# Splitting the step from mixer output to expert gathers by 128 tokens, with query blocks between the expert groups

## The chip, the cores and the metric

The kernel runs on one core of a Trainium2 chip. The metric is the device time of one execution in microseconds: the median of several. The profile comes from one execution that the hardware profiler recorded; its span runs from the first to the last instruction.

## What is computed

Two layers of feed-forward and mixing (until about 1704 us) and then a "second block" on 256 tokens of 1024 channels. Only the end of that block matters here: the output projection `w_out`, a norm, and PEER, which picks for each token and each of 8 heads 16 experts out of 128 x 128 and adds up their v rows.

```python
def rms_norm(x, g):
    y = x * lax.rsqrt(jnp.mean(x * x, axis=-1, keepdims=True) + EPS)
    return y * g

x = x + merged @ w_out                      # merged: gated sum of two branches
h2 = rms_norm(x, norm2_g)
x = x + peer(h2, peer_w_q, sub_keys, expert_u, expert_v)
return rms_norm(x, final_norm_g)

def peer(h, w_q, sub_keys, expert_u, expert_v):      # per 128 tokens
    q = (h @ w_q).reshape(tb, 8, 2, 128)
    scores = einsum("thpc,hpnc->thpn", q, sub_keys)
    s_top, i_top = top_k(scores, 16)
    cand = s_top[:, :, 0, :, None] + s_top[:, :, 1, None, :]
    best, pos = top_k(cand.reshape(tb, 8, 256), 16)
    idx = ...                                        # i_top by pos, 128 * first + second
    gate = softmax(best)
    act = gelu(einsum("tkd,td->tk", expert_u[idx], h))
    return einsum("tk,tkd->td", gate * act, expert_v[idx])
```

A row norm's factor (one number per token) does not change which scores are largest, and it can be multiplied in at the softmax and at the Gelu, where queries and dots are linear in h2.

## The kernel before

Each engine has one program in order, written by hand; semaphores (`S....at(...)`) join them. Weights come in blocks of 256 columns, 1 MB, over SyncE's queue into a ring of six slots (`sync_load`): a block is loaded when block minus six has been used. A product of one block with all 256 tokens is 32 records of TensorE (L337 for `w_branch`, `w_out`, `w_q`).

The order around the change: the branch products and w_out on TensorE, VectorE adding each w_out block to the residual (L2175); the turns of the sub-keys (L2207); the norm before PEER ("norm2", L617 to L663); then 8 blocks of queries one after the other (L337), each with a copy to SBUF (ScalarE L447), the scores against the sub-keys (TensorE L2241), and their copy (L2249). Blocks 0 and 1 also turn half of h into rows by token (L2222). VectorE's `vector_choose` makes a choice: the 16 best of each 128 scores, the 16 best of the 256 pair sums, and a decode of their places into expert numbers (L2326 to L2344); ScalarE's Exp (L2358) and VectorE's `vector_gate` make the softmax.

The expert phase has 32 groups: 16 pairs of 128 tokens and head, two groups of 8 experts each. GpSimd (`pool_rows`, L2379) issues 512 gathers by index, each of 128 rows of 4 KB (one expert row per token, 524 KB), in the order U0 U1 V0 U2 V1 U3 V2 and so on, U being 8 gathers from the u table and V 8 from the v table. A gathered tile goes to a home in SBUF, 12 homes for u and 17 for v; row r takes home r modulo 12 (or 17) and waits until the row before it in this home was used: by VectorE's dot (L2388) for u, by TensorE's weighted sum for v. For group i VectorE does 8 dots with pieces of a later choice between them, ScalarE Gelu (L2416), VectorE weighs (`vector_weigh`), ScalarE makes 8 diagonal matrices (L2425), and TensorE adds 8 v rows (L2439, four records per row). A last norm over rows ends the kernel (L2513 to L2528).

## Time and profile before

| | us |
|---|---|
| median of three runs | 2725.33 (2725.09 to 2726.52) |
| span of the profiled execution | 2723.1 |
| TensorE busy | 2531.1 (93%) |
| VectorE busy | 1616.2 (59%) |
| ScalarE busy | 964.1 (35%) |
| GpSimd busy | 822.8 (30%) |
| gathers (q0), of all DMA traffic | 268.47 of 557.36 MB |

A busy TensorE over the whole span says little about the last quarter, in which it adds v rows as they land. The page's share of busy time is an average over stages with different limits; the rows further down are taken from the last 800 us alone. A row of the timeline gives start, duration, engine, line, operation and what the engine waited for; several records on end are merged with xcount.

### The profile page before, as it was taken

What the parts mean: (1) busy time and instruction counts of PE and PEld (TensorE: products, weight loads), DVE (VectorE), ACT (ScalarE), POOL (GpSimd) and SP (SyncE); (2) the same over time, 40 slices, a digit from 0 to 9 for tenths busy, and PEclk for the clock granted to TensorE, in tenths of its full rate; (3) what the DMA queues carried; (4) which work ended last, traced back from release to release, by engine and by line L of the source; (5) the groups of instructions that cost most, each with busy time, mean ns of one, the idle gap of its engine ahead of it and who ended that gap; (6) DMA issues with size and microseconds to landing.
All of it is one profiled execution on the core that took longest, in us unless ns stands there. A gap on an engine that the chain in (4) does not pass through costs nothing.

```text
span 2723.1 us, 37712 instructions
## 1 busy us (share of the span) xinstructions
PE 2531.1 (93%) x15542; PEld 2127.1 (78%) x15542; DVE 1616.2 (59%) x3087; ACT 964.1 (35%) x1549; POOL 822.8 (30%) x683
## 2 busy tenths in 40 slices
PE   7999999999999999999999999999999877877777
PEld 7998998989999998998989998888786333333333
DVE  6557894535556557894635555343438676676653
ACT  5444553514444444553413431352213122122111
POOL 1005871000000005871000000000007777777773
PEclk9999999999999999999999999999899888889889
...
GB/s 212 188 171 122 186 175 113 18 82 140 186 186 140 186 176 124 185 167 111 29 80 140 186 186 139 132 136 112 74 160 407 409 409 409 409 410 409 409 410 263
DMA packets 324732, 557.36 MB, mean 205 GB/s; under 512 B 16200, under 2 KB 245586, under 8 KB 324562
## 3 DMA queue, kind: packets, MB, share of 16 engines
...
q0 software_dynamic: 73728, 268.47, 24.8%
...
q14 instruction: 46, 0.38, 0.0%
HBM read 553.85 MB, written 1.05 MB: 204 GB/s over the span
## 4 chain that ended last, share of the span: by engine, by line
PE 71%; DMA 12%; DVE 9%; POOL 3%; issue 2%; ACT 1%; SPq 0%; DVEq 0%; POOLq 0%
PE bank L337 15%; PE bank L406 9%; PE bank L407 9%; PE bank L408 9%; PE bank L2439 5%; DMA weights<-in_peer_v,gdn_conv 4%; DMA proj<-in_peer_v,gdn_conv 3%; DMA proj<-in_peer_u,gdn_conv 3%; PE banks_to L407 3%; PE banks_to L406 3%; PE banks_to L408 3%; DVE banks_to L966 3%; PE banks_to L1159 2%; POOL proj L2379 2%; PE banks_to L337 2%; DVE gdn_conv L1051 2%
## 5 line engine op out<-in xcount | busy, mean ns | idle before, releaser
L406 PE MATMUL bank<-operand_hi,weights_high 128*128 128x256 f32 x2432 | 687.5, 283 | 3.7 <-DVE operand_lo L763 2.1
L407 PE MATMUL bank<-operand_lo,weights_high 128*128 128x256 f32 x2432 | 682.6, 281 | 0.0
L408 PE MATMUL bank<-operand_hi,weights_low 128*128 128x256 f32 x2432 | 682.0, 280 | 0.0
L406 PEld LDWEIGHTS bank<-operand_hi,weights_high 128*128 128x128 f32 x2432 | 458.8, 189 | 7.2 <-issue 3.7
L407 PEld LDWEIGHTS bank<-operand_lo,weights_high 128*128 128x128 f32 x2432 | 460.1, 189 | 0.2
L408 PEld LDWEIGHTS bank<-operand_hi,weights_low 128*128 128x128 f32 x2432 | 459.5, 189 | 0.0
L384 POOL TENSOR_TENSOR weights_low<-weights,weights_high 128x1024 fp32r<-128x1024 f32 x128 | 309.9, 2460 | 458.9 <-ACT weights_high L347 458.6
L347 ACT CAST weights_high<-weights 128x1024 fp32r<-128x1024 f32 x392 | 386.0, 1043 | 74.5 <-DMA weights<-in_ffn_w_in 74.5
L398 DVE TENSOR_TENSOR weights_low<-weights,weights_high 128x1024 fp32r<-128x1024 f32 x264 | 308.3, 1222 | 91.9 <-ACT weights_high L347 91.9
L2439 PE MATMUL bank<-proj,residual 128*128 128x512 f32 x484 | 241.7, 658 | 61.6 <-DMA proj<-in_peer_v,gdn_conv 60.1
L2439 PE MATMUL bank<-weights,residual 128*128 128x512 f32 x480 | 238.3, 655 | 63.5 <-DMA weights<-in_peer_v,gdn_conv 63.5
L2388 DVE CUSTOM_DVE_ANT_0 proj<-proj,banks_to 128x1024 f32<-128x1024 f32 x172 | 206.2, 1212 | 142.6 <-DMA proj<-in_peer_u,gdn_conv 137.3
L697 POOL TENSOR_TENSOR residual<-residual,branch 128x512 f32<-128x512 f32 x12 | 15.2, 1269 | 853.9 <-DVE branch L640 853.9
L2439 PEld LDWEIGHTS bank<-proj,residual 128*128 128x128 f32 x484 | 101.2, 213 | 199.3 <-issue 193.9
L337 PE MATMUL bank<-operand,weights 128*128 128x256 f32 x1152 | 254.9, 382 | 1.1 <-DVE operand L640 1.1
L2439 PEld LDWEIGHTS bank<-weights,residual 128*128 128x128 f32 x480 | 100.1, 212 | 198.8 <-issue 197.4
L337 PEld LDWEIGHTS bank<-operand,weights 128*128 128x128 f32 x1152 | 220.1, 192 | 32.1 <-issue 1.3
L406 PE MATMUL banks_to<-ffn_gated_hi,weights_high 128*128 128x256 f32 x704 | 198.8, 282 | 8.9 <-DVE ffn_gated_lo L852 8.9
L408 PE MATMUL banks_to<-ffn_gated_hi,weights_low 128*128 128x256 f32 x704 | 198.4, 282 | 0.0
L407 PE MATMUL banks_to<-ffn_gated_lo,weights_high 128*128 128x256 f32 x704 | 198.4, 282 | 0.0
L2379 POOL DMA_INDIRECT proj<-in_peer_u,gdn_conv x172 | 162.1, 942 | 108.4 <-DVE gdn_conv L2344 49.2
L966 DVE SCALAR_TENSOR_TENSOR banks_to<-proj,cnv_dw_cols,banks_to 128x254 f32<-128x254 f32 (+28 forms) x464 | 181.5, 483 | 0.0
...
## 6 DMA issues: line engine op xcount, KB each, us to landing
...
```

The lines of the kernel that those rows point to most:

```text
L337: ins = t.matmul(out, raw[:, k, q * P:(q + 1) * P], x[:, k, :], start=(k == 0), stop=(k == KT - 1))
L347: S.high.by(X.scalar.copy(halves(high)[q], halves(m.raw[b % SLOTS])[q]), b, q)
L384: S.rest.by(X.gpsimd.tensor_tensor(halves(m.low[b % SLOTS])[q], halves(m.raw[b % SLOTS])[q], halves(mix_high(m, l, i))[q].bitcast(F32), AL ...
L398: S.low.by(X.vector.tensor_tensor(halves(m.low[b % SLOTS])[q], halves(m.raw[b % SLOTS])[q], halves(ffn_high(m, stage, i))[q].bitcast(F32), ...
L406: t.matmul(out, w_hi, x_hi, start=start, stop=False, skip_group_check=skip)
L407: t.matmul(out, w_hi, x_lo, start=False, stop=False, skip_group_check=skip)
L408: return t.matmul(out, w_lo, x_hi, start=False, stop=stop, skip_group_check=skip)
L966: ins = v.scalar_tensor_tensor(out=acc(c)[:, s:NT], in0=glu(c)[:, 0:NT - s], scalar=weight(k, c), in1=acc(c)[:, s:NT], op0=ALU.mult, op1=A ...
L1051: S.tap.by(X.vector.scalar_tensor_tensor(out=m.conv[:, c, s:NT], in0=m.two(b % BANKS)[:, q, 0:NT - s], scalar=m.layer[l].gdn_w[:, 24 * k + ...
L2379: landed[r % len(homes)].by(X.gpsimd.indirect_dma_start(out=home, out_offset=None, in_=table, in_offset=at), r)
L2388: S.dotted.by(X.vector.tensor_tensor_reduce(out=u, in0=u, in1=K.h_tok[:, n // HEADS, :], scale=1.0, scalar=0.0, op0=ALU.mult, op1=ALU.add, ...
L2439: ins = t.matmul(m.bank[2 * half + c][:, :], K.diag[p][:, s, :], K.v[r % len(K.v)][0][:, c * 512:c * 512 + 512], start=(i % HALF == 0 and ...
```

## The change

1. The second block's w_out is done for tokens 0 to 127 first, block by block, with VectorE's residual add and ScalarE's gain for the same half; the queries of head 0 for these tokens follow in chunks of two of their eight k tiles, between the w_out blocks. Scores of heads 0 and 1 for the first half stay in PSUM, where VectorE reads them. The first choice decodes its first 8 places before it finds the other 8, and GpSimd's U0 waits for these 8 alone.
2. Then half a block of queries 1, turns of h, w_out for tokens 128 to 255, and what depends on it. VectorE's two residual adds of that half (`vector_out_late`) stand behind dots 3 and 7 of group 0.
3. norm2 goes: h is x times the gain; ScalarE squares the rows of x by token (`token_sum`), VectorE and ScalarE make the factor `K.r`, and Exp and Gelu take it as their scale.
4. Queries 3 to 7 with their scores go between the expert groups 0 to 4 on TensorE. w_q blocks 2 to 7 are loaded early, past the ring, into tiles that are free by then; the sub-keys' load and turns stand ahead of branch_m.
5. The first 64 rows (groups 0 to 7) of u and of v use only 8 homes each; after that row r takes home (r - 56) modulo 12 (or 17).

```diff
+    @staticmethod
+    def home(homes, r):
+        return r % ROWS_EARLY if r < ROWS_SWITCH else (r - ROWS_SWITCH + ROWS_EARLY) % len(homes)
...
+    for i in range(4):
+        sync_load(X, m, S, first["branch_l", 2] + i, columns(io["w_branch_lru_2"], 0, i * 256))
+    sync_load(X, m, S, first["sub_keys", 2], io["peer_sub_keys_2"][0].rearrange("h s n c -> n (h s) c"), keys_slot(m))
+    X.sp.wait_ge(*S.tap.at("mlc", 3, KT - 1))
+    X.sp.wait_ge(*S.used.at(first["mlstm", 2]))
+    sync_query(X, m, S, K, io, 2)
+    X.sp.wait_ge(*S.lru_dve.at("y"))
+    sync_query(X, m, S, K, io, 3)
+    sync_query(X, m, S, K, io, 4)
+    for name, w in (("branch_m", "w_branch_mlstm_2"), ("w_out", "w_out_2")):
+        for i in range(4):
             sync_load(X, m, S, first[name, 2] + i, columns(io[w], 0, i * 256))
-
-
-def tensor_block_two(X, m, S):
+            if (name, i) == ("w_out", 0):
+                X.sp.wait_ge(*S.used.at(first["branch_l", 2] + 3))
+                sync_query(X, m, S, K, io, 5)
+            if (name, i) == ("w_out", 1):
+                X.sp.wait_ge(*S.branch_pool.at(3))
+                sync_query(X, m, S, K, io, 6)
+                X.sp.wait_ge(*S.mlstm_dve.at("y", 3))
+                sync_query(X, m, S, K, io, 7)
+
+
+def sync_query(X, m, S, K, io, j):
+    S.query_in[j].by(X.sync.dma_start(K.w_q[j][:, :, :], columns(io["peer_w_q_2"], 0, j * 256)), j)
```

The new products and their order on TensorE:

```diff
+def tensor_out_half(X, m, S, b, half, out):
...
+    block = RING.first["w_out", 2] + b
...
+    for q in range(2):
+        for k in range(KT):
...
+            ins = X.tensor.matmul(out[:, q * P:(q + 1) * P], raw[:, k, q * P:(q + 1) * P], m.y[:, k, half * P:(half + 1) * P],
+                                  start=(k == 0), stop=(k == KT - 1))
+    if half:
+        S.used.by(ins, block)
+    else:
+        S.half_pe.by(ins, "out", b)
...
+
+def tensor_first_query(X, m, S, K, c):
+
+    X.pe.wait_ge(*S.gained.at(0, c))
+    for q in range(2):
+        for k in (2 * c, 2 * c + 1):
+            ins = X.tensor.matmul(m.bank[4 + q][:, 0:P], K.w_q[0][:, k, q * P:(q + 1) * P], m.operand[:, k, 0:P],
+                                  start=(k == 0), stop=(k == KT - 1))
...
+
+def tensor_query(X, m, S, K, j):
+
+    bank = 2
+    X.bank_free(bank)
+    X.pe.wait_ge(*S.query_in[j].at(j))
+    for q in range(2):
+        for k in range(KT):
+            ins = X.tensor.matmul(m.bank[bank][:, q * NT:(q + 1) * NT], K.w_q[j][:, k, q * P:(q + 1) * P], m.operand[:, k, :],
+                                  start=(k == 0), stop=(k == KT - 1))
+    S.used.by(ins, RING.first["peer_q", 2] + j)
...
+
+def tensor_later_scores(X, m, S, K, h):
+
+    X.bank_free(3)
+    X.pe.wait_ge(*S.out_act.at(RING.first["peer_q", 2] + h, 1))
+    for half in range(1 if h < 2 else 0, 2):
+        ins = tensor_half_scores(X, m, S, K, h, half, m.four(3)[:, 2 * half:2 * half + 2, :])
     S.score_pe.by(ins, "scores", h)
...
+def tensor_entry(X, m, S, K):
...
+    for b in range(4):
+        X.bank_free(b)
+        tensor_out_half(X, m, S, b, 0, m.bank[b])
+        X.free[b] = [S.half_x.at(0, b)]
...
+        else:
+            tensor_first_query(X, m, S, K, b - 1)
+    tensor_first_query(X, m, S, K, 3)
+    X.free[4], X.free[5] = [S.out_act.at(first, 0)], [S.half_x.at("query")]
+    w.wait_ge(*S.score_act.at("keys", 3))
+    X.bank_free(6)
+    w.wait_ge(*S.out_act.at(first, 0))
+    w.wait_ge(*S.half_x.at("query"))
+    S.score_pe.by(tensor_half_scores(X, m, S, K, 0, 0, K.first_scores[0]), "first_scores", 0)
...
+    w.wait_ge(*S.loaded[(first + 1) % SLOTS].at(first + 1))
+    tensor_query_half(X, m, S, K, 1, 0, 7)
+    for n in (0, 1):
+        tensor_turn_quarter(X, m, S, "h", m.operand, n, 4 + n)
...
+    S.score_pe.by(tensor_half_scores(X, m, S, K, 1, 0, K.first_scores[1]), "first_scores", 1)
...
+    for b in range(4):
...
+        tensor_out_half(X, m, S, b, 1, m.bank[b // 2][:, b % 2 * NT:(b % 2 + 1) * NT])
...
+    w.wait_ge(*S.half_x.at(1, 1))
     for n in range(4):
...
+        tensor_turn_quarter(X, m, S, "x", m.x, n, X_BANKS[n])
+    for j in range(2):
+        w.wait_ge(*S.gained.at(1, 0))
+        w.wait_ge(*S.gained.at(1, 1))
+        tensor_query_half(X, m, S, K, j, 1, 2)
+        tensor_later_scores(X, m, S, K, j)
...
+    for n in (2, 3):
+        tensor_turn_quarter(X, m, S, "h", m.operand, n, 4 + n)
+    tensor_query(X, m, S, K, 2)
+    tensor_later_scores(X, m, S, K, 2)
```

Choice, scale and the expert programs:

```diff
+def vector_entry(X, m, S, K):
+    for b in range(4):
+        vector_out_half(X, m, S, 0, b, pairs_of(b), m.bank[b][:, 0:NT], S.half_pe.at("out", b))
...
+def vector_out_late(X, m, S, i):
+    vector_out_half(X, m, S, 1, i, slice(4 * i, 4 * i + 4), m.bank[i][:, :], S.used.at(RING.first["w_out", 2] + 2 * i + 1))
...
+    w.wait_ge(*(S.score_pe.at("first_scores", h) if n < 2 else S.score_act.at("scores", h)))
+    full = [K.first_scores[n][:, s, :] if n < 2 else K.scores[:, 2 * n + s, :] for s in range(2)]
+    rest, top, top_i = ([t[:, s, :] for s in range(2)] for t in (K.lists, K.top, K.top_i))
+    yield from vector_best8(X, step, full, top, top_i, 0)
+    yield from vector_without_best8(X, step, full, rest, top)
+    yield from vector_best8(X, step, rest, top, top_i, 8)
...
+    yield from vector_best8(X, step, [K.pairs], [K.best], [K.pos], 0)
+    if n == 0:
+        yield from vector_decode(X, S, K, step, n, slice(0, 8))
+    yield from vector_without_best8(X, step, [K.pairs], [K.pairs], [K.best])
+    yield from vector_best8(X, step, [K.pairs], [K.best], [K.pos], 8)
+    yield from vector_decode(X, S, K, step, n, slice(8 if n == 0 else 0, 16))
     S.choose.by(v.tensor_scalar(K.gate[p], K.best, K.best[:, 0:1], None, ALU.subtract), n, "logits")
...
     X.act.wait_ge(*S.choose.at(n, "logits"))
-    S.exp.by(X.scalar.activation(K.gate[p], K.gate[p], ACT.Exp, accum_out=K.sum), n)
+    r = K.r[:, n // HEADS:n // HEADS + 1]
+    S.exp.by(X.scalar.activation(K.gate[p], K.gate[p], ACT.Exp, scale=r, accum_out=K.sum[n % 2]), n)
...
 def pool_rows(X, m, S, K, i, homes, landed, freed, table):
...
+    X.pool.wait_ge(*S.choose.at(n, "chosen", 16 if i else 8))
...
+        at = K.home(homes, r)
+        home, block = homes[at]
+        for before in K.earlier(homes, r):
+            X.pool.wait_ge(*freed.at(*row_of(before)))
+        if not K.earlier(homes, r) and block is not None:
             X.pool.wait_ge(*S.used.at(block))
...
-    S.gelu.by(X.scalar.activation(K.acts[i % 2], K.dots[i % 2], ACT.Gelu), i)
+    r = K.r[:, i // HALF:i // HALF + 1]
+    S.gelu.by(X.scalar.activation(K.acts[i % 2], K.dots[i % 2], ACT.Gelu, scale=r), i)
...
         for s in range(GROUP):
             vector_dot(X, m, S, K, i, s)
-            if s == 1 and i:
+            if s == 1 and i > 1:
                 vector_weigh(X, m, S, K, i - 1)
-            if s == 4 and i == 0:
+            if i == 0 and s in (3, 7):
+                vector_out_late(X, m, S, s // 4)
...
+            if i == 1 and s == 3:
                 vector_gate(X, m, S, K, 0)
+            if i == 1 and s == 6:
+                vector_weigh(X, m, S, K, 0)
...
-            for _ in islice(choice, 2 if i else 3):
+            for _ in islice(choice, 2 if i not in (0, 2) else 3):
...
 def scalar_experts(X, m, S, K):
     for i in range(GROUPS):
-        if i >= 2:
-            scalar_gelu(X, m, S, K, i)
-        if i and i % 2 == 0 and i // 2 + 1 < CHOICES:
+        if i % 2 == 0 and i // 2 + 1 < CHOICES:
             scalar_choose(X, m, S, K, i // 2 + 1)
...
         scalar_diagonals(X, m, S, K, i)
+        if i + 1 < GROUPS:
+            scalar_gelu(X, m, S, K, i + 1)
+        if 3 + i < HEADS:
+            scalar_take_query(X, m, S, K, 3 + i)
...
 def tensor_experts(X, m, S, K):
     for i in range(GROUPS):
         tensor_group(X, m, S, K, i)
+        if 3 + i < HEADS:
+            tensor_query(X, m, S, K, 3 + i)
+            tensor_later_scores(X, m, S, K, 3 + i)
```

On TensorE, the stretch from the last block of queries to the first rows of group 0 before (L337 queries, L2241 scores with queries in `ffn_silu` or `ffn_gated`, L2222 turns of x, L2439 v rows):

```order
L337 MATMUL bank<-operand,weights 128x256 [waits weights_loaded3]
L337 MATMUL bank<-operand,weights 128x256 x15
L2241 MATMUL bank<-branch,ffn_silu 128x128 [waits block_out_by_act,scores_out]
L2241 MATMUL bank<-branch,ffn_silu 128x128 x3
L2241 MATMUL bank<-branch,ffn_gated 128x128 [waits block_out_by_act,scores_out]
L2241 MATMUL bank<-branch,ffn_gated 128x128 x3
L2222 MATMUL bank<-ident,residual 128x128 x12
L2222 MATMUL bank<-ident,residual 128x128 [waits scores_out]
L2222 MATMUL bank<-ident,residual 128x128 x3
L2439 MATMUL bank<-proj,residual 128x512 [waits diagonals,v_row_in0,scores_out]
L2439 MATMUL bank<-proj,residual 128x512
L2439 MATMUL bank<-proj,residual 128x512 [waits v_row_in1,diagonals]
```

and in the change, from the last rows ahead of group 0 to the first row of group 1 (L2314 queries, L2322 scores, L2635 v rows):

```order
L2314 MATMUL bank<-operand,proj 128x256 [waits query_weights_in2]
L2314 MATMUL bank<-operand,proj 128x256 x15
L2322 MATMUL bank<-spare,ffn_silu 128x128 [waits block_out_by_act,scores_out]
L2322 MATMUL bank<-spare,ffn_silu 128x128 x3
L2635 MATMUL bank<-weights,residual 128x512 [waits v_row_in0,diagonals]
L2635 MATMUL bank<-weights,residual 128x512
...
L2635 MATMUL bank<-weights,residual 128x512 [waits v_row_in7,diagonals]
L2635 MATMUL bank<-weights,residual 128x512
L2314 MATMUL bank<-operand,proj 128x256 [waits query_weights_in3]
L2314 MATMUL bank<-operand,proj 128x256 x15
L2322 MATMUL bank<-spare,ffn_gated 128x128 [waits block_out_by_act,scores_out]
L2322 MATMUL bank<-spare,ffn_gated 128x128 x3
L2635 MATMUL bank<-weights,residual 128x512 [waits v_row_in0,diagonals]
```

Query and scores now stand between the last v row of a group and the first of the next; the scores wait for ScalarE's copy of the queries, the next group for ScalarE's diagonals.

On GpSimd, from U1 to V1 before (homes named by the tile they lie in):

```order
L2379 DMA proj<-in_peer_u,gdn_conv 128x1024 [waits u_dotted] x4
L2379 DMA proj<-in_peer_v,gdn_conv 128x1024 x8
L2379 DMA proj<-in_peer_u,gdn_conv 128x1024 [waits u_dotted,choose_step]
L2379 DMA proj<-in_peer_u,gdn_conv 128x1024 [waits u_dotted] x3
L2379 DMA weights<-in_peer_u,gdn_conv 128x1024 [waits u_dotted] x4
L2379 DMA weights<-in_peer_v,gdn_conv 128x1024 [waits weights_used]
...
L2379 DMA proj<-in_peer_u,gdn_conv 128x1024 [waits u_dotted] x8
L2379 DMA operand<-in_peer_v,gdn_conv 128x1024
L2379 DMA proj<-in_peer_v,gdn_conv 128x1024 [waits expert_sum] x7
```

and in the change:

```order
L2574 DMA proj<-in_peer_u,gdn_conv 128x1024 [waits u_dotted] x3
L2574 DMA weights<-in_peer_u,gdn_conv 128x1024 [waits u_dotted] x4
L2574 DMA weights<-in_peer_v,gdn_conv 128x1024 [waits weights_used]
L2574 DMA weights<-in_peer_v,gdn_conv 128x1024
L2574 DMA weights<-in_peer_v,gdn_conv 128x1024 [waits weights_used]
...
L2574 DMA proj<-in_peer_u,gdn_conv 128x1024 [waits u_dotted,choose_step]
L2574 DMA proj<-in_peer_u,gdn_conv 128x1024 [waits u_dotted] x3
L2574 DMA weights<-in_peer_u,gdn_conv 128x1024 [waits u_dotted] x4
L2574 DMA weights<-in_peer_v,gdn_conv 128x1024 [waits expert_sum] x8
L2574 DMA proj<-in_peer_u,gdn_conv 128x1024 [waits u_dotted] x4
```

V1's eight rows waited for w_q blocks 4 to 7 or an empty home, and U3 stood behind them (V0's eight waited for nothing); now V0 waits for w_out's and the first queries' last use, and each row of V1 waits for TensorE's sum of the same row of group 0 (`expert_sum`).

On ScalarE, in the change, around groups 0 and 1 (L2552 Exp, L2621 diagonals, L2612 Gelu, L2427 copy of queries, L2432 copy of scores):

```order
L2621 ACTIVATE residual<-ident,gdn_conv 128x128 [waits expert_weighed]
L2621 ACTIVATE residual<-ident,gdn_conv 128x128 x7
L2612 ACT_TABLE_LOAD
L2612 ACTIVATE gdn_conv<-gdn_conv 128x8 [waits u_dotted]
L2427 COPY ffn_gated<-bank 128x512 [waits weights_used]
L2432 COPY gdn_conv<-bank 128x2x256 [waits score_products]
L2621 ACTIVATE residual<-ident,gdn_conv 128x128 [waits expert_weighed]
L2621 ACTIVATE residual<-ident,gdn_conv 128x128 x7
L2612 ACTIVATE gdn_conv<-gdn_conv 128x8 [waits u_dotted]
L2427 COPY ffn_silu<-bank 128x512 [waits weights_used]
```

The diagonals of group 1 now stand behind the copies of queries and scores of head 3, and Exp with a table load ahead of the diagonals of every even group.

## Rows read from the trace of the kernel before

**Rows 1.** Windows: length, busy PE, PEld, DVE, ACT, POOL, granted clock, DMA share, GB/s.

```profile
2060.00:2350.00 290.00, 236.89 (x567) 110.30 (x565) 197.06 (x552) 66.97 (x176) 218.90 (x234) 0.91 1.03 409
```

**Rows 2.** Chain of waits, 1900 to 2723: start us, us, what.

```profile
2253.74 16.72 DMA weights<-in_peer_v,gdn_conv
...
2662.33 23.56 DMA proj<-in_peer_v,gdn_conv
2686.02 29.91 PE bank L2439 x64
```

**Rows 3.** Timeline of GpSimd from its first gather: start us, us, instruction, idle before.

```profile
2034.35 1.17 POOL L2379 DMA_INDIRECT proj<-in_peer_u,gdn_conv  x1 [49.18 <-DVE gdn_conv L2344]
2035.82 0.94 POOL L2379 DMA_INDIRECT proj<-in_peer_u,gdn_conv  x1 [0.30 <-issue]
```

**Rows 4.** Timeline of TensorE (start us, us, records merged, idle before).

```profile
1947.26 30.79 PE L337 MATMUL bank<-operand,weights 128*128 128x256 f32 x128
1977.89 27.79 PE L337 MATMUL bank<-branch,weights 128*128 128x256 f32 x128
...
2022.11 1.13 PE L2241 MATMUL bank<-branch,ffn_silu 128*128 128x128 f32 x8
2023.08 7.07 PE L337 MATMUL bank<-operand,weights 128*128 128x256 f32 x32
...
2082.94 13.97 PE L2439 MATMUL bank<-proj,residual 128*128 128x512 f32 x32 [1.54 <-ACT residual L2425]
...
2166.28 6.32 PE L2439 MATMUL bank<-proj,residual 128*128 128x512 f32 x8 [3.86 <-DMA proj<-in_peer_v,gdn_conv]
```

**Rows 5.** Timeline of VectorE: a residual add, the first choice, dots of group 0.

```profile
1978.81 0.69 DVE L2171 TENSOR_TENSOR branch<-proj 128x512 f32<-128x512 f32 x1
...
2024.29 0.49 DVE L2301 MAX8 gdn_conv<-gdn_conv 128x8 f32<-128x128 f32 x2
...
2028.39 0.42 DVE L2304 FIND_INDEX8 gdn_conv<-gdn_conv 128x8 uint32<-128x256 f32 x1
...
2030.36 0.17 DVE L2334 TENSOR_SCALAR gdn_conv<-gdn_conv 128x16 uint32<-128x16 uint32 x1
...
2030.93 0.43 DVE L2339 TENSOR_TENSOR gdn_conv<-gdn_conv 128x256 f32<-128x256 f32 x1
...
2038.86 1.22 DVE L2388 CUSTOM_DVE_ANT_0 proj<-proj,banks_to 128x1024 f32<-128x1024 f32 x1 [4.66 <-PE bank L2241]
...
2056.20 1.22 DVE L2388 CUSTOM_DVE_ANT_0 proj<-proj,banks_to 128x1024 f32<-128x1024 f32 x1
```

**Rows 6.** Landing of GpSimd's gathers, line L2379, 2030 to 2100.

```profile
DMA to landing us min/median/max: 4.4/7.6/10.4
```

**Rows 7.** Timeline of ScalarE: copy, table load, x copies, diagonals, a square.

```profile
2038.86 0.59 ACT L2249 COPY gdn_conv<-bank 128x512 f32<-128x512 f32 x1 [0.30 <-PE bank L2241]
...
2078.46 1.28 ACT L2416 ACT_TABLE_LOAD   x1
...
2080.34 2.05 ACT L2230 COPY branch<-bank 128x512 f32<-128x512 f32 x4
2082.25 4.80 ACT L2425 ACTIVATE residual<-ident,gdn_conv 128x128 f32<-128x128 f32 x16
...
2717.27 1.06 ACT L2513 ACTIVATE spare<-branch 128x1024 f32<-128x1024 f32 x1 [27.32 <-DVE branch L2408]
```

**Rows 8.** Windows (columns as rows 1) and TensorE's timeline after idle times.

```profile
208.00:213.00 5.00, 4.23 (x22) 4.24 (x23) 0.69 (x1) 3.97 (x5) 3.99 (x2) 0.66 0.90 223
824.00:829.00 5.00, 4.03 (x34) 4.04 (x35) 3.23 (x4) 4.66 (x7) 0.00 (x0) 1.00 0.63 204
2166.00:2173.00 7.00, 6.72 (x10) 2.94 (x11) 1.25 (x4) 1.80 (x4) 5.17 (x7) 0.60 1.03 410
...
208.77 0.45 PE L406 MATMUL banks_to<-ffn_gated_hi,weights_high 128*128 128x256 f32 x1 [2.23 <-DVE ffn_gated_lo L852]
...
824.97 0.38 PE L406 MATMUL banks_to<-ffn_gated_hi,weights_high 128*128 128x256 f32 x1 [2.23 <-DVE ffn_gated_lo L852]
```

304 lines of the change are left out of this document (179 added, 125 removed).

## Prediction

> **What bounds the kernel now.** I read the windows first. From 2060 to 2350 us the DMA engines are busy all the time (share 1.03, 409 GB/s), while TensorE (236.89 of 290 us), VectorE and GpSimd have idle time [rows 1]. The chain of waits agrees: its long pieces are landings of gathers on which TensorE waits, up to the one that ends at 2685.89; behind that come the last sixteen v rows on TensorE, 29.9 us, and the last norm [rows 2]. So the end is the time at which gather number 496 lands, plus a tail that the change leaves alone. Between gathers 176 and 496 (landings 2253.74 + 16.72 = 2270.46 and 2662.33 + 23.56 = 2685.89) lie 320 gathers in 415.4 us: **1.298 us per gather** is the pace of the DMA, against 524 KB / 409 GB/s = 1.282 us as a bare estimate. GpSimd issues one in 1.243 us (0.94 and 0.30 of issue) [rows 3], a little faster, so a backlog builds up and GpSimd hardly matters. Whoever wants a shorter kernel must start the gathers earlier and then keep them going without a hole. Today they start at 2034.35, where GpSimd has waited 49.18 us for the first choice [rows 3].
>
> **The change, first part: the first gather.** w_out starts at 1977.89 and takes 27.79 us for four blocks of 256 tokens [rows 4]; a block for 128 tokens is an eighth, 3.47 us. The last part of its operand is there at 1978.81 + 0.69 = 1979.5 [rows 5]; 20 of the first half block's 32 records need it, 20 x 0.109 = 2.2, so 1981.7. Three more half blocks are 10.4 us, and the three chunks of the query that go between them 0.87 us each, an eighth of the 7.07 us of a block of queries [rows 4]: 1994.7. Residual add and gain of the last tiles show about 0.4 us behind the chunk before; the last chunk ends at 1996.2. Copies of 0.3 us and four matmuls for half a head's scores (half of the 8 records in 1.13 us [rows 4]), 0.5 us, make 1997.0; with a semaphore 1997.25. The all-token sums of the norm, its root, reciprocal and scaling are off this path: their place is taken by a scale in Exp and Gelu. The choice then costs, from its first MAX8 at 2024.29 to the first list of best pairs at 2028.39 + 0.42 = 2028.81, 4.5 us; the decode's small operations 0.57 us (2030.36 to 2030.93); six operations on 128 elements instead of 256 about 0.33 us each, 2.0 us, between half of the 0.43 and all of it [rows 5]; two small ones 0.4; GpSimd's start 0.3. Sum 7.8 us: **first gather at 2005.0, 29.35 us earlier.** w_q blocks 2 to 7 and the sub-keys load earlier into tiles that are free by then; their cover is TensorE's time in the branch and output products, and if it fails the price is the rival D below.
>
> **Second part: when the first group's sum can start on TensorE.** This decides more, because of the homes: v rows of groups 0 to 7 use eight homes only, so each v gather of group i+1 waits until TensorE has done the same row of group i, and GpSimd's queue stands behind it. Before, the stock of 17 v homes let GpSimd run on.
> Rows 4 to 7 of group 0 also wait for TensorE's last use of query blocks 0 and 1, about 2040, and gathers 24 to 31 queue behind them; both land before they are needed.
> The other 128 tokens' w_out, four half blocks behind half a block of queries 1 and two turns, ends about 2016. What follows waits for VectorE: the second residual add stands behind dot 7 of group 0. The first u row lands 4.4 us after its issue, the shortest landing of that stretch [rows 6], at 2009.4; from the first dot to the start of the eighth lie 2056.20 - 2038.86 = 17.3 us in the trace before, pieces of choice 1 among them [rows 5], and I take the same here: 2026.7, plus the dot 1.22 and the add 0.69 (a bound from above by the 256-token add): 2028.7. From there in a row: gains of the last tiles 1.2 us (four of 0.30), four x copies 2.05, two squares 2 x 1.16 and about 0.3 of waits, to 2034.6; then copy 0.4, scores 0.7, half a block of queries 3.5, copy 0.45, scores 0.7, to 2040.4; turns 0.9 and queries 2 at 7.07: 2048.3. Then copy 0.59, scores 1.25, copy 0.59, Gelu 0.2 and Exp 0.4 with a table load of 1.28 each, the gate 0.6, two dots 2.4, weighing 0.2, the first diagonal 0.30: 2057.4 [rows 4, 5, 7]. TensorE has been idle for 13 us before these products; after an idle 3.86 us eight records took 6.32 us, and the granted clock over that stretch was 0.60 [rows 4, 8]. Such a loss of 2.5 us goes in, between 0 and 4.5: **group 0 starts at 2060.0.**
>
> **Third part: the cycles.** For i = 0 to 4 TensorE does group i (13.75 us of its 13.97 once pipelined), queries 3+i (7.07), waits for their copy (0.59), does scores (1.2), waits for ScalarE's second copy (0.59) and the first diagonal (0.4): **23.7 us**. Where the next group is even, Exp with a table load stands ahead of the diagonals on ScalarE: 1.28 + 0.4 more, **25.4 us** [rows 4, 7]. The DMA would need 16 x 1.298 = 20.8 us for the 16 gathers of a cycle, GpSimd 19.9. So TensorE's own order becomes the bound: it takes 3 to 5 us too long in each of five cycles. ScalarE's and VectorE's other work of a cycle (Gelu, dots, weighing) lies beside TensorE's group, free; in odd groups VectorE's gate waits for Exp, which delays the last three u rows' dots, and nothing on the path needs those soon.
> Group 5 starts at 2060.0 + 3 x 23.7 + 2 x 25.4 = 2181.9. Its last row is done 13.9 us later; then v row 7 of group 6 is issued (2195.8), then gather 120, the first u row of group 8, at 2197.1, landing 4.4 later: **2201.5**. From here the homes no longer bind (the order above 64 rows uses all 12 and 17) and the pace is the DMA's again, with the same tail. In the trace before gather 120 landed at 2270.46 - 56 x 1.298 = 2197.8. **The sum is +3.7 us**: 120 gathers that could have gone out in 149.2 us take 192.1, and the 29.35 us won at the start are used up.
> The profiled execution has 2723.05 us of span; the median of the runs, 2725.33, lies 2.3 above it, and I keep that: **2725.3 + 3.7 = 2729.0 us.** A difference below 0.2%, 5.45 us, is about what a measurement of this kernel can't tell from none.
> A rule on the landing would move little. The shortest landing in the rows is 4.4 us [rows 6]. The Trainium skill, "DMA: Bandwidth & Descriptors", section "Anatomy of one DMA — SWDGE (gpsimd) path", fits 2.0 us plus bytes at 436 GB/s, 3.2 us for 524 KB as an estimate; by it the sum would be 1.2 us less for the start and for gather 120 each, 2726.6. The trace doesn't agree (4.4), and the row stands.
> Bounds of what the trace does not show: the clock of the start -2.5 to +2; landing with some backlog up to the median 7.6, +3.2; even cycles' clock 0 to +3.4; branch_m's first quarter, which took 30.79 us where w_out's 128 records took 27.79 [rows 4], and may run faster now that the sub-keys' turns fill an idle time of TensorE ahead of it, -3.0 to 0. Together the forecast's own range is 2720 to 2737.
>
> **The rivals.** *B, faster: the cycle stays the DMA's.* If query and scores are hidden better than I think (a cycle of at most 20.8 us decides), the lead that TensorE leaves at group 0 is kept. v row 7 of group 1 is gather 39, issued at 2074.0, landed at 2078.4; before, it landed at 2197.8 - 81 x 1.298 = 2092.7. That is 14.3 us earlier: **2711**; were group 0 not late either, the whole 29.35: 2696. For it: TensorE was busy for 236.89 of 290 us before [rows 1], so it has room on the average; against it: the five cycles' items stand in a row on one engine and are waited for one by one. Chance 0.14.
> *C, slower: the clock falls in each cycle.* TensorE stands still twice per cycle, about 0.7 and 1.1 us, and 2.7 where Exp comes. After an idle 1.54 us group 0's 32 records run at full pace [rows 4]; after 2.23 us both occur: granted 0.66 over the 5 us at 208, 1.00 at 824 [rows 8]. A stretch of 3.4 us at half clock costs 1.7, one of 5.6 costs 2.8. With one such stretch in each of five cycles +8.5, with two +17: **2737 to 2746**. The Trainium skill, "TensorE: Matmul & The Clock Gate", section "A second HAM failure mode: psum-queue depth-cycling", says that short idle times between groups of matmuls can make the clock go back and forth; this is that case, and of the two stops of 2.23 us one bears it out and one doesn't. Chance 0.24.
> *D, slower: the first gather is no earlier,* because a load or a wait on SyncE's one queue (six blocks of queries of 1 MB ahead of w_out) makes w_out or query 0 late. The cycles stay, so the sum is 3.7 + 29.35: **2758**. Against it: these loads are 6 x 2.6 us at 409 GB/s, spread over 100 us. Chance 0.05.
>
> **How the numbers follow.** Forecast 0.57, B 0.14, C 0.24, D 0.05. Left out of the range are D and most of B, together under 0.2; so it reaches from a little below the forecast's range to C's end: **2717 to 2745**. Faster by over 0.2% (below 2719.9): B and 0.04 of the forecast, 0.18. Within 0.2%: 0.39 of the forecast. Slower (above 2730.8): C, D and 0.14 of the forecast, 0.43.
>
> **What would show it.** Right: first gather near 2005; GpSimd waiting for TensorE's v rows in groups 1 to 6; starts of TensorE's groups 0 to 5 at distances of 23.7 and 25.4 us; DMA share clearly below 1 from 2005 to 2200 and 409 GB/s after; gather 120 landing near 2201, the last gather's issue near 2685. Wrong: a cycle at 21 us or less (B), a granted clock below 0.9 in the cycles (C), w_out waiting for a load (D), or TensorE's group 0 away from 2060 by more than 5 us.

## The result, and the profile after

The change is slower: 2735.53 us median of six runs (2731.38 to 2737.43) against 2725.21 us (2724.26 to 2726.52), ratio 1.0035 with a 95% interval of 1.0025 to 1.0046: about 10 us, a third of a percent. The profiled execution has 2731.0 us of span, 7.9 more than the one of before, and took 2732.51.

The chain of waits first (start us, us, what):

```profile
2001.84 4.43 DMA proj<-in_peer_u,gdn_conv
...
2229.42 8.03 DMA proj<-in_peer_v,gdn_conv
...
2670.05 23.45 DMA proj<-in_peer_v,gdn_conv
2693.64 30.26 PE bank L2635 x64
```

The first gather lands 4.43 us after its issue at 2001.84. Gather 144 (issued 2229.42) lands at 2237.45, gather 496 at 2693.50: 352 gathers in 456.05 us, 1.296 us each, the pace of before [rows 2], and behind it again 30 us of v rows. So from gather 144 on nothing has changed but the time at which it runs, 7.6 us later than before at gather 496. The windows say where the time went (columns as [rows 1]):

```profile
2002.00:2056.00 54.00, 32.50 (x237) 30.62 (x236) 32.19 (x95) 15.03 (x32) 28.45 (x30) 0.82 0.80 283
2056.00:2184.00 128.00, 115.66 (x360) 67.21 (x360) 74.83 (x213) 26.29 (x66) 76.53 (x81) 0.96 0.88 321
2212.00:2400.00 188.00, 140.91 (x288) 59.62 (x288) 122.24 (x340) 40.07 (x103) 142.30 (x151) 0.91 1.03 409
```

From 2002 to 2056 us the DMA engines are busy for 0.80, from 2056 to 2184 for 0.88 (321 GB/s), and only from about 2212 for 1.03, where before they were from 2060 [rows 1]. TensorE's timeline (start us, us, records merged, idle before):

```profile
1928.92 1.47 PE L1931 MATMUL banks_to<-branch,spare 128*128 128x256 f32 x8
...
1933.91 3.62 PE L932 MATMUL bank<-gdn_conv,onehot_columns 128*4 128x256 f32 x16 [1.77 <-ACT gdn_conv L2032]
...
1943.25 30.14 PE L354 MATMUL bank<-operand,weights 128*128 128x256 f32 x128
1974.17 7.41 PE L2274 MATMUL bank<-branch,weights 128*128 128x128 f32 x64 [0.78 <-DVE proj L2210]
...
2025.96 1.97 PE L2254 MATMUL bank<-ident,residual 128*128 128x128 f32 x8 [12.70 <-DVE residual L2393]
...
2029.43 3.89 PE L2298 MATMUL bank<-operand,weights 128*128 128x128 f32 x32
...
2040.01 7.07 PE L2314 MATMUL bank<-operand,proj 128*128 128x256 f32 x32
...
2056.24 16.09 PE L2635 MATMUL bank<-weights,residual 128*128 128x512 f32 x32 [7.25 <-ACT residual L2621]
2072.16 7.07 PE L2314 MATMUL bank<-operand,proj 128*128 128x256 f32 x32
2080.00 1.13 PE L2322 MATMUL bank<-spare,ffn_gated 128*128 128x128 f32 x8 [0.77 <-ACT ffn_gated L2427]
2082.10 14.00 PE L2635 MATMUL bank<-weights,residual 128*128 128x512 f32 x32 [0.97 <-ACT residual L2621]
...
2107.58 15.70 PE L2635 MATMUL bank<-weights,residual 128*128 128x512 f32 x32 [2.68 <-ACT residual L2621]
...
2133.06 14.00 PE L2635 MATMUL bank<-weights,residual 128*128 128x512 f32 x32 [0.98 <-ACT residual L2621]
...
2158.54 15.70 PE L2635 MATMUL bank<-weights,residual 128*128 128x512 f32 x32 [2.68 <-ACT residual L2621]
...
2184.02 27.73 PE L2635 MATMUL bank<-weights,residual 128*128 128x512 f32 x64 [0.98 <-ACT residual L2621]
```

Turns of the sub-keys now fill the time ahead of 1933.91 (idle 1.77). w_out starts at 1974.17. TensorE waits 12.70 us for VectorE's second residual add (to 2025.96) and 7.25 us ahead of group 0 (to 2056.24). Then come five cycles of a group, a block of queries, scores: the groups start at 2056.24, 2082.10, 2107.58, 2133.06, 2158.54 and 2184.02, 25.86 and four times 25.48 us apart. Groups 1 and 3 follow an idle 0.97 us and take 14.00 us; groups 2 and 4 follow 2.68 us, ScalarE's Exp and its table load, and take 15.70. The granted clock over such a cycle, in windows:

```profile
2082.00:2107.00 25.00, 22.04 (x72) 13.04 (x72) 8.55 (x30) 4.90 (x13) 13.39 (x15) 1.00 0.95 344
2107.00:2123.00 16.00, 15.42 (x32) 6.78 (x33) 15.49 (x40) 4.16 (x12) 9.43 (x10) 0.89 0.70 235
```

Group 1 with the queries behind it ran at 1.00, group 2 at 0.89. On GpSimd (timeline, of the first gather, two v rows of V1, a u row of U4, the last v row of V3, and the last v row of V6 with gather 120):

```profile
2001.84 1.17 POOL L2574 DMA_INDIRECT proj<-in_peer_u,gdn_conv  x1 [48.95 <-DVE gdn_conv L2505]
...
2062.30 1.07 POOL L2574 DMA_INDIRECT weights<-in_peer_v,gdn_conv  x1 [1.07 <-PE bank L2635]
...
2069.16 0.94 POOL L2574 DMA_INDIRECT weights<-in_peer_v,gdn_conv  x1 [0.78 <-PE bank L2635]
...
2109.95 0.94 POOL L2574 DMA_INDIRECT weights<-in_peer_u,gdn_conv  x1 [6.42 <-DVE gdn_conv L2583]
...
2123.55 0.94 POOL L2574 DMA_INDIRECT weights<-in_peer_v,gdn_conv  x1 [0.35 <-PE bank L2635]
...
2198.29 0.94 POOL L2574 DMA_INDIRECT weights<-in_peer_v,gdn_conv  x1 [0.78 <-PE bank L2635]
2199.54 0.94 POOL L2574 DMA_INDIRECT proj<-in_peer_u,gdn_conv  x1 [0.30 <-DVE gdn_conv L2502]
```

Each of V1's rows waits for TensorE's sum of the same row of group 0, 1.72 us apart like the rows of a sum; gather 120 goes out at 2199.54. Its own row among the DMA issues (out<-in, queue, count, us to landing) has the landing:

```profile
proj<-in_peer_u,gdn_conv POOLq DMA_INDIRECT x1, 7.2
```

A second wait stands in cycles 2 and 4: 6.42 us for a dot on VectorE, which itself stands at choice 2's gate until Exp (in cycle 4, choice 3's). It costs next to nothing here: the last v row of that cycle, at 2123.55, is released by TensorE again.

An execution's stages before the change differ by a few us from one to the next: TensorE's last piece of the mLSTM begins at 1928.92 here, and at 1930.53 in the trace of before. In the table below the span from the first gather to the end is therefore the cleaner measure: 688.8 us before (2723.1 - 2034.35), **729.2 us** in the change. The first gather is 32.5 us earlier, the stretch behind it 40.4 us longer. The table gives it for the one profiled execution of each variant.

### The profile page after: what moved, and what is told of

Its sections match the earlier page's. It is cut to its first block, busy times and chain, and to the rows that moved or that the text cites. A ratio compares the mean times of both kernels' runs of the same rounds, so it can differ in the third digit from the quotient of the medians.

```text
span 2731.0 us, 38033 instructions
## 1 busy us (share of the span) xinstructions
PE 2527.3 (93%) x15698; PEld 2127.6 (78%) x15698; DVE 1606.2 (59%) x3079; ACT 972.8 (36%) x1567; POOL 825.8 (30%) x683
## 4 chain that ended last, share of the span: by engine, by line
PE 73%; DVE 11%; DMA 9%; POOL 3%; ACT 2%; issue 1%; SPq 0%; DVEq 0%; POOLq 0%
PE bank L354 12%; PE bank L423 9%; PE bank L424 9%; PE bank L425 9%; PE bank L2635 7%; DMA proj<-in_peer_u,gdn_conv 4%; DMA proj<-in_peer_v,gdn_conv 3%; PE banks_to L423 3%; PE banks_to L424 3%; PE banks_to L425 3%; DVE banks_to L983 3%; PE banks_to L1176 2%; PE banks_to L354 2%; DVE gdn_conv L1068 2%; PE bank L1176 2%; PE bank L2314 2%
## 5 line engine op out<-in xcount | busy, mean ns | idle before, releaser
L2635 PE MATMUL bank<-weights,residual 128*128 128x512 f32 x608 | 295.8, 647 | 67.2 <-DMA weights<-in_peer_v,gdn_conv 51.7
L2635 PEld LDWEIGHTS bank<-weights,residual 128*128 128x128 f32 x608 | 124.8, 208 | 232.8 <-issue 213.1
L2583 DVE CUSTOM_DVE_ANT_0 proj<-proj,banks_to 128x1024 f32<-128x1024 f32 x160 | 192.0, 1212 | 127.6 <-DMA proj<-in_peer_u,gdn_conv 127.0
L2635 PE MATMUL bank<-proj,residual 128*128 128x512 f32 x372 | 187.9, 665 | 50.6 <-DMA proj<-in_peer_v,gdn_conv 50.6
L2635 PEld LDWEIGHTS bank<-proj,residual 128*128 128x128 f32 x372 | 78.5, 214 | 158.2 <-issue 156.5
L354 PE MATMUL bank<-operand,weights 128*128 128x256 f32 x896 | 197.6, 382 | 0.0
L354 PEld LDWEIGHTS bank<-operand,weights 128*128 128x128 f32 x896 | 171.7, 192 | 24.4 <-DVE operand L2118 0.6
L2574 POOL DMA_INDIRECT proj<-in_peer_u,gdn_conv x160 | 150.9, 943 | 97.7 <-DVE gdn_conv L2505 49.0
## 6 DMA issues: line engine op xcount, KB each, us to landing
weights<-in_mix_w_in SPq DMA_DIRECT2D x64, 1024.0 KB, 11.4
```

What stands on the lines that cost most here:

```text
L354: ins = t.matmul(out, raw[:, k, q * P:(q + 1) * P], x[:, k, :], start=(k == 0), stop=(k == KT - 1))
L2574: landed[at].by(X.gpsimd.indirect_dma_start(out=home, out_offset=None, in_=table, in_offset=index), r)
L2583: S.dotted.by(X.vector.tensor_tensor_reduce(out=u, in0=u, in1=K.h_tok[:, n // HEADS, :], scale=1.0, scalar=0.0, op0=ALU.mult, op1=ALU.add, ...
L2635: ins = t.matmul(m.bank[2 * half + c][:, :], K.diag[p][:, s, :], K.v[K.home(K.v, r)][0][:, c * 512:c * 512 + 512], start=(i % HALF == 0 an ...
```

## The experiments

My theory: until group 5, GpSimd's order of gathers is tied to TensorE's cycle through the eight v homes, and the cycle, with queries, scores and two copies in a row, is longer than the DMA needs for its 16 gathers. Rivals: the clock alone; ScalarE's and VectorE's waits; or eight homes being too few whatever TensorE does.

| variant | median us | ratio to before, 95% | first gather to end, us |
|---|---|---|---|
| before | 2725.3 | 1 | 688.8 |
| the change, again | 2734.6 | 1.0034 (1.0021 to 1.0048) | 729.9 |
| Exp early | 2728.4 | 1.0010 (1.0001 to 1.0019) | 722.1 |
| growing homes | 2734.2 | 1.0031 (1.0020 to 1.0042) | 727.8 |
| no queries between groups | 2712.1 | 0.9952 (0.9937 to 0.9967) | 707.0 |
| residual add early | 2727.9 | 1.0012 (1.0003 to 1.0021) | 722.9 |
| and ScalarE's entry order | 2722.1 | 0.9988 (0.9979 to 0.9997) | 715.6 |
| Exp early, growing homes | 2718.1 | 0.9975 (0.9965 to 0.9985) | 712.6 |
| all four edits | 2704.3 | 0.9924 (0.9910 to 0.9937) | 697.8 |
| and weighing late | 2701.4 | 0.9911 (0.9896 to 0.9926) | 695.2 |
| all four, queries ahead of group 0 | 2715.7 | 0.9966 (0.9952 to 0.9980) | 708.7 |

**The change again.** No edit.

> The changed kernel once more, beside the three variants of this call on the same chip. Both theories: about 2735 us, group 0 of TensorE's sums near 2056 us and group 5 near 2184 us, gather 120 issued near 2199.5 us. Its six times lay between 2731.4 and 2737.4, three times as wide as those of the kernel before; if that belongs to the kernel it shows here again.

2734.55 us (2733.49 to 2736.21), group 0 at 2057.82 and group 5 at 2185.79, gather 120 at 2201.30: the same picture.

**Exp early.** In ScalarE's expert program:

```diff
-        if i % 2 == 0 and i // 2 + 1 < CHOICES:
-            scalar_choose(X, m, S, K, i // 2 + 1)
+        if i == 0:
+            scalar_choose(X, m, S, K, 1)
...
         if i + 1 < GROUPS:
             scalar_gelu(X, m, S, K, i + 1)
+        if i % 2 and (i + 1) // 2 + 1 < CHOICES:
+            scalar_choose(X, m, S, K, (i + 1) // 2 + 1)
```

> ScalarE's Exp for choice 2 and later, with its table load, moves from ahead of the diagonals of an even group to behind the Gelu of the group before, beside TensorE's sum. Theory (TensorE's row of work per cycle is the bound of the first 120 gathers): the idle time ahead of groups 2 and 4 falls from 2.68 to about 0.98 us and the half-clock stretch behind it (15.70 us for a group instead of 14.00) goes too; 2 x (1.70 + 1.70) = 6.8 us, gather 120 at 2192.7, time about 2728.7. Rival (only the table load's 1.70 us counts, the clock falls anyway): 3.4 us, 2732. Rival (the DMA or GpSimd is the bound there): no change, 2735.5.

2728.39 us, 6.2 less than the change beside it. TensorE's timeline, groups 2 and 4:

```profile
2106.38 14.00 PE L2635 MATMUL bank<-weights,residual 128*128 128x512 f32 x32 [0.98 <-ACT residual L2621]
...
2153.94 14.00 PE L2635 MATMUL bank<-weights,residual 128*128 128x512 f32 x32 [0.97 <-ACT residual L2621]
```

Both now follow an idle 0.98 us and run at full pace; the cycles are 23.8 us, gather 120 goes out at 2193.23. That is the theory's 6.8 us, nearly. The rival in which the DMA is the bound there is out, and so is the one in which only the table load counts (3.4 us). The clock alone is out too: groups 1 to 4 now run at full pace, and from the first gather to the end it still takes 722.1 us where it took 688.8 before.

**Growing homes.** 8 homes for u; for v a list in the order in which TensorE leaves them:

```diff
-GROUP, U_ROWS, V_ROWS = 8, 12, 17
+GROUP, U_ROWS, V_ROWS = 8, 8, 21
+def v_homes(groups):
+    free, out = list(range(8)) + [8, 9], []
+    for i in range(groups):
+        out += free[:8]
+        free = free[8:] + out[-8:] if i else free[8:] + out[:8]
+        free += {0: [10, 11], 1: [12, 13], 2: [14, 15], 3: [16, 17], 4: [18, 19, 20]}.get(i, [])
+    return out
...
-        return r % ROWS_EARLY if r < ROWS_SWITCH else (r - ROWS_SWITCH + ROWS_EARLY) % len(homes)
+        return r % U_ROWS if len(homes) == U_ROWS else V_HOME[r]
```

> v rows take over the homes of the query blocks one after the other as TensorE leaves them (8 homes for u, 8 growing to 21 for v) instead of 8 each until row 64. TensorE's order is the same. Theory (the wait of v row s of group i+1 for the sum of row s of group i is what ties GpSimd to TensorE's cycle): v rows of group 6 may go out 28 us earlier, but the u rows 5 to 7 of groups 4 and 6 still wait for VectorE, which stands at the gate of choice 2 and 3 until Exp (2107 and 2158 us); from u row 5 of group 6 at 2160.9 us it is 27 gathers of 1.27 us to gather 120: 2195.2 instead of 2199.5, time about 2731. If that wait of VectorE does not matter: over 15 us less, 2720 or below. Rival (homes do not matter, TensorE's time for the queries alone does): no change, 2735.5.

2734.2 us: no change that can be measured, and 3 us from what I expected; by the time alone the rival (homes do not matter) would stand. The wait for VectorE has taken the place of the v rows' wait, as GpSimd's timeline shows at u row 5 of U6:

```profile
2164.30 0.94 POOL L2585 DMA_INDIRECT weights<-in_peer_u,gdn_conv  x1 [10.21 <-DVE gdn_conv L2594]
```

It waits 10.21 us, and gather 93 goes out 158.2 us after the first gather (159.5 in the change again). Gather 120 then goes out 193.1 us after the first, 5 us earlier than in the change again (198.1) and as I expected. But I had counted the time of issue, and the DMA had gained less. The chain of waits has its landing:

```profile
2199.13 8.96 DMA proj<-in_peer_u,gdn_conv
```

It takes 8.96 us, where gather 120 took 7.2 in the change, so it lands 202.0 us after the first gather instead of 204.9; gather 496 lands 690.2 us after the first instead of 691.7. Alone, this run does not tell whether homes matter; the pair below does.

**No queries between the groups.** Query blocks 3 to 7 and their scores are left out, and heads 3 to 7 choose by head 2's scores (short form of the edit):

```diff
         tensor_group(X, m, S, K, i)
-        if 3 + i < HEADS:
-            tensor_query(X, m, S, K, 3 + i)
-            tensor_later_scores(X, m, S, K, 3 + i)
...
     half, h = HEAD_TURNS[n]
+    h = min(h, 2)
```

> Left out: query blocks 3 to 7 and their scores (TensorE, and ScalarE's copies); heads 3 to 7 use head 2's scores, so their gathers read head 2's experts. Homes as in the change. Theory: with no queries between the groups a cycle is 14 us of sums, shorter than the DMA's 20.8 us for 16 gathers, so from gather 39 (issued at 2072.6 us) all goes at 1.298 us: gather 120 issued near 2175, 22 us or more earlier, time about 2711 to 2714. Rival (eight homes are too few in any case, or ScalarE and VectorE hold the cycle): less than 8 us gained, 2728 or above.

2712.05 us, 22.5 less than the change beside it, with the same eight homes. TensorE's timeline, and a window (columns as [rows 1]):

```profile
2057.76 30.05 PE L2637 MATMUL bank<-weights,residual 128*128 128x512 f32 x64 [7.25 <-ACT residual L2623]
2092.19 15.67 PE L2637 MATMUL bank<-weights,residual 128*128 128x512 f32 x32 [4.38 <-DMA weights<-in_peer_v,gdn_conv]
2112.99 15.99 PE L2637 MATMUL bank<-weights,residual 128*128 128x512 f32 x32 [5.13 <-DMA weights<-in_peer_v,gdn_conv]
```

```profile
2082.00:2400.00 318.00, 247.50 (x494) 104.74 (x492) 212.74 (x593) 65.69 (x172) 240.19 (x256) 0.87 1.03 409
```

Groups 0 and 1 run into each other, and from group 2 on TensorE waits for v rows to land, with the DMA engines busy for 1.03. The gathers themselves are no faster, though they fetch head 2's experts again: 1.299 us each from gather 144 (landing 2216.17) to 496 (2673.51). So eight homes are enough when a cycle is short; it is the queries between the groups that make them too few. This is the run that bears the theory out most directly.

**Residual add early.**

```diff
-            if i == 0 and s in (3, 7):
-                vector_out_late(X, m, S, s // 4)
+            if i == 0 and s in (3, 4):
+                vector_out_late(X, m, S, s - 3)
```

> VectorE's second residual add for tokens 128 to 255 stands behind dot 4 of group 0 instead of dot 7; w_out for them is done at 2013.3 us, dot 4 ends at about 2018.7, so the add ends near 2019.4 instead of 2025.9. Theory: everything from there to TensorE's group 0 moves up by 6.5 us, and with it the five cycles: time 6.5 us less than the change, about 2728.5. Rival (from there to group 0 something else is last: the copies and Exp on ScalarE or the dots): less than 2 us.

2727.89 us. TensorE's timeline, the x turns and group 0:

```profile
2019.54 1.97 PE L2254 MATMUL bank<-ident,residual 128*128 128x128 f32 x8 [5.87 <-DVE residual L2393]
...
2050.17 16.27 PE L2635 MATMUL bank<-weights,residual 128*128 128x512 f32 x32 [7.26 <-ACT residual L2621]
```

The idle time ahead of the turns falls from 12.70 to 5.87 us, and group 0 starts 6.1 us earlier than in the change; from the first gather to the end it is 6.3 us less.

**ScalarE's entry order besides.**

```diff
     scalar_choose(X, m, S, K, 0)
+    scalar_choose(X, m, S, K, 1)
+    scalar_gelu(X, m, S, K, 0)
     scalar_take_query(X, m, S, K, 2)
-    scalar_gelu(X, m, S, K, 0)
...
-        if i % 2 == 0 and i // 2 + 1 < CHOICES:
+        if i and i % 2 == 0 and i // 2 + 1 < CHOICES:
             scalar_choose(X, m, S, K, i // 2 + 1)
```

> As the variant with the early residual add, and besides Exp of choice 1 and Gelu of group 0 stand ahead of ScalarE's copies of queries and scores 2, since what they read is there at 2026 us. Theory: the 7.25 us in which TensorE waits between scores 2 and group 0 (two table loads, the gate, two dots) shrink to about 1.2: another 6 us, time about 2722.5. Rival as there: less than 2 us from each.

2722.08 us. The idle time ahead of group 0 is 0.98 instead of 7.25 us:

```profile
2047.30 15.70 PE L2636 MATMUL bank<-weights,residual 128*128 128x512 f32 x32 [0.98 <-ACT residual L2622]
```

With these two edits the change is a small gain; both only move instructions on VectorE and ScalarE.

**Exp early with growing homes.** The two edits above together.

> Both edits at once: Exp of the later choices beside the sums, and v homes that grow. Alone they gave 6.5 us and about 1 us. Theory (each of two waits hid the other: v rows wait for TensorE's same row, and u rows for VectorE that waits for Exp): together far more than the sum. By TensorE's starts (2056.2 and cycles of 23.8 us) the last gather that waits is number 87 at about 2128 us, landing near 2133; in the kernel before it landed at 2197.8 - 33 x 1.298 = 2155.0. From there both go at the DMA's pace: 22 us less than before, about 2703. Rival (the two add up): 2727.

2718.11 us. By the ratios the pair gives 0.0059 (16 us), where the edits alone gave 0.0024 and 0.0003: each wait did hide the other. But it is 15 us short of what I expected, and the next run shows why in a clearer trace.

**All four edits.** Exp early, growing homes, the residual add early and ScalarE's entry order.

> All four edits. Theory: group 0 starts near 2044 us, and the last gather that waits is number 71 at about 2097 us; from there the DMA's pace alone, 32 us less than the kernel before: about 2693. Rival (the edits add up: 6.5, 1, and 12.5 us less than the change): 2715. Rival (TensorE cannot keep up with 45 us of queries between the groups): above 2705, with the DMA's share below 1 around 2100 to 2200 us.

2704.32 us, between the theory and the rival in which the edits add up, and just short of the third (above 2705, with the DMA's share below 1). Gather 71 goes out at 2098.5, as expected, but the DMA does not stay full (windows, columns as [rows 1]):

```profile
2060.00:2110.00 50.00, 46.51 (x156) 28.05 (x155) 33.31 (x92) 10.48 (x26) 37.80 (x41) 1.00 1.03 409
2110.00:2135.00 25.00, 23.26 (x79) 14.15 (x78) 16.26 (x52) 5.39 (x14) 15.72 (x17) 1.00 1.02 402
2135.00:2160.00 25.00, 23.26 (x79) 14.12 (x79) 12.55 (x30) 5.09 (x12) 17.92 (x20) 1.00 1.00 385
2160.00:2185.00 25.00, 23.26 (x67) 11.68 (x66) 16.91 (x52) 10.11 (x27) 14.13 (x15) 1.00 0.92 335
```

TensorE's granted clock is 1.00 throughout. VectorE's timeline has the reason, at the weighing (L2605):

```profile
2097.82 0.17 DVE L2605 TENSOR_TENSOR gdn_conv<-gdn_conv 128x8 f32<-128x8 f32 x1 [6.77 <-ACT gdn_conv L2624]
...
2120.18 0.17 DVE L2605 TENSOR_TENSOR gdn_conv<-gdn_conv 128x8 f32<-128x8 f32 x1 [8.42 <-ACT gdn_conv L2624]
...
2145.39 0.17 DVE L2605 TENSOR_TENSOR gdn_conv<-gdn_conv 128x8 f32<-128x8 f32 x1 [8.87 <-ACT gdn_conv L2624]
...
2167.74 0.17 DVE L2605 TENSOR_TENSOR gdn_conv<-gdn_conv 128x8 f32<-128x8 f32 x1 [11.26 <-ACT gdn_conv L2624]
```

Weighing group i stands behind dot 1 of group i+1 and waits for Gelu i, and on ScalarE that stands behind the diagonals of group i-1, which TensorE's cycle times. While VectorE waits, no dot frees a u home, and GpSimd stands behind it, here 3.16 us:

```profile
2170.36 0.94 POOL L2586 DMA_INDIRECT proj<-in_peer_u,gdn_conv  x1 [3.16 <-DVE gdn_conv L2595]
```

The pair above has four such waits too (8.64, 9.77, 8.87 and 11.26 us). I had not counted this tie.

**Weighing late.**

```diff
-            if s == 1 and i > 1:
+            if s == (7 if i <= 7 else 1) and i > 1:
                 vector_weigh(X, m, S, K, i - 1)
```

> As the variant with all four edits, and VectorE weighs group i-1 behind dot 7 of group i instead of dot 1, for groups up to 7. In the trace of all four edits VectorE stands at that weighing until ScalarE's Gelu, which is tied to TensorE's cycle by the diagonals ahead of it: 6.8, 8.4, 8.9 and 11.3 us in four cycles, and u rows wait for the dots behind it; the DMA's share falls to 0.92 to 1.00 from 2135 to 2185 us. Theory (this is the third tie of the gathers to TensorE's cycle, and the last): DMA share 1.03 all the way from 2060 us, time near 2694. Rival (the DMA would lag there anyway): 2704.

2701.36 us, 3.0 less than all four edits; the two intervals (0.9910 to 0.9937 and 0.9896 to 0.9926) overlap, so the times alone do not show the gain. The trace shows the tie: the DMA's share is now 1.03 up to 2160 us, with one dip left (windows):

```profile
2060.00:2110.00 50.00, 46.52 (x151) 27.23 (x150) 33.58 (x91) 10.48 (x26) 37.27 (x41) 1.00 1.03 409
2135.00:2160.00 25.00, 23.26 (x79) 14.11 (x79) 16.47 (x47) 5.09 (x12) 18.98 (x20) 1.00 1.03 408
2160.00:2185.00 25.00, 23.26 (x74) 12.99 (x73) 12.95 (x37) 11.54 (x32) 13.39 (x15) 1.00 0.94 351
```

and VectorE's row for it is the gate of choice 4, which waits for Exp:

```profile
2172.47 0.16 DVE L2555 RECIPROCAL gdn_conv<-gdn_conv 128x1 f32<-128x1 f32 x1 [11.54 <-ACT gdn_conv L2564]
```

So it was a third tie, but not the last. What is left, 6.4 us over the 688.8 of before, is the start and the stretch with this dip. Counted from the first gather, gather 71 lands at 102.5 us (99.8 before) and gather 144 at 200.6 (194.2 before): 2.6 us are lost by the first, 3.8 between the two. At the start U1's rows wait for the first dots, and the DMA share of the first 25.65 us is 0.85, where it was 0.93 before.

**Queries ahead of group 0.** From the variant with all four edits, with all 21 v homes in order and ScalarE's copies moved along (short form):

```diff
-    tensor_query(X, m, S, K, 2)
-    tensor_later_scores(X, m, S, K, 2)
+    for j in range(2, HEADS):
+        tensor_query(X, m, S, K, j)
+        tensor_later_scores(X, m, S, K, j)
...
-        if 3 + i < HEADS:
-            tensor_query(X, m, S, K, 3 + i)
-            tensor_later_scores(X, m, S, K, 3 + i)
```

> As the variant with all four edits, but queries 3 to 7 with their scores stand ahead of group 0 again, not between the groups, and all 21 v homes come in order (Gelu of group 1 ahead of query 4's copy, so that VectorE is not held). Group 0 starts near 2044 + 5 x 9 = 2089 us; gather 53 (row 5 of V2) waits for its first row, gather 55 goes out near 2095 and lands at 2100; before, it landed at 2197.8 - 65 x 1.298 = 2113.4. Then the DMA's pace: 13 us less than before, about 2712, and so 8 more than with queries between the groups. Rival (the place of the queries makes no difference once the homes follow): 2704. Rival (queries between the groups are what costs, ahead of them they are free): 2695 or below.

2715.74 us, 11.4 more than with queries between the groups. TensorE ends the scores near 2090 and starts group 0 at 2091.02; GpSimd waits for the queries' homes and then for the first rows of the sum:

```profile
2070.81 0.94 POOL L2589 DMA_INDIRECT proj<-in_peer_v,gdn_conv  x1 [6.62 <-PE bank L2324]
...
2094.68 0.94 POOL L2589 DMA_INDIRECT weights<-in_peer_v,gdn_conv  x1 [2.83 <-PE bank L2650]
```

So queries between the groups are the better place, once the homes follow TensorE closely.

## Why the prediction was right, and where it was off

The forecast was 2729.0 us, the measured median 2735.5; the range of 2717 to 2745 holds it, and slower had the largest chance. The mechanism held: the first gather came earlier by what was forecast and somewhat more, and the cycles of TensorE took it back. The size was too small. By the prediction's own line of 0.2% (5.45 us) its +3.7 us was no difference that can be told; the measured +10.3 is one. Of the 6.5 us between forecast and median, 5.2 lie at the landing of gather 120: cycles +5.9, issue behind group 5 +0.3, landing +2.8, group 0 -3.8. The gathers behind it took back 1.3, the tail added 0.3, and the median's distance from the span 2.2. Part of the closeness is luck: the early group 0 hid more than half of what the cycles lost. Point by point:

- **First gather:** 2005.0 forecast, 2001.84 measured. Half of the 3.2 us is the earlier start of the whole stage in this execution (1928.92 against 1930.53), in which the change has no part; 2.1 us lie between there and w_out (47.36 us before, 45.25 now, with an idle time of 1.77 in place of 3.52), and the stretch behind took 0.6 us more than forecast (27.67 instead of 27.1). The bound that I had put on this place (-3.0 to 0) holds it.
- **Group 0:** 2060.0 forecast, 2056.24 measured, 3.8 us early. The 2.5 us for half clock did not fall where I put them, in the products ahead (32 records in 3.89 us), but in group 0 itself, which took 16.09 us. Without them the forecast would have been 2057.5, and group 0 came only 1.3 us ahead of that, though the first gather came 3.2 us ahead: from VectorE's add (2025.96, forecast 2028.7) to the end of queries 2 (2047.08, forecast 2048.3) the chain took 1.5 us more than I had added up.
- **Cycles:** the one into an even group was 25.4 us forecast and 25.48 measured. The other was 23.7 forecast and 25.48 measured, because the even group itself ran slow: 15.70 instead of 14.00 us behind an idle 2.68. The step that failed is the term "even cycles' clock 0 to +3.4", of which I took 0; it measured 2 x 1.78 = 3.6, and with 2.2 for group 0 the five cycles came out 5.9 us longer than forecast. That is rival C, at two fifths to a fifth of its price, and its sign, a granted clock below 0.9, came in these two groups (0.89 in each): its mechanism showed where Exp came, and not at the idle times of 0.8 and 1.0 us. With Exp early the stop and the slow group went together. The Trainium skill, "TensorE: Matmul & The Clock Gate", section "A second HAM failure mode: psum-queue depth-cycling", says that frequent short idle times between groups of matmuls make the clock go back and forth. The trace agrees for the stops of 2.68 us, and not for those of 0.97 us in groups 1, 3 and 5.
- **Gather 120:** issue 2197.1 forecast, 2199.54 measured. It landed 7.2 us after that, at 2206.7, not 4.4. The term was the shortest landing of the stretch, and the DMA had some backlog by then. It is 2.8 us too little (1.6 in the change again, with 6.0); the bound (+3.2) holds it. The first gather, with nothing ahead of it, took 4.43 us.
- **End:** gather 496 landed 7.6 us later than before, against 3.7. The median lies 4.5 above the profiled span, where I had kept the 2.3 of before.
- **Signs:** GpSimd waited for TensorE row by row in groups 1, 2 and 4 and for four rows of 6; in 3 and 5 it stood at a u row first, and TensorE released only the first and the last v row. The DMA share, 0.80 and 0.88 and then 1.03 at 409 GB/s, came as forecast.
- **Sums:** the items of a cycle add up to 23.6 and not 23.7; at full clock (Exp early) it measured 23.78. The last query chunk ends at 1996.0 by its terms, not 1996.2. The lower bounds give 2723.5, not 2720. The 30.79 us are all four blocks of branch_m, not its first quarter, which is where the granted clock was low (0.61 from 1947 to 1955); they took 30.14 in the change.
- **Rivals:** B (2711) needed a cycle of at most 20.8 us. It did not come, but leaving the queries out gave it: 2712.1. D did not come.
- The sentence that VectorE's gate delays rows that "nothing on the path needs soon" held for the change as it stands. It stopped holding as soon as the v rows were set free: then that wait, and after it the weighing's, was last.
